# A streaming encoder layer on eight cores: own-frame queries moved into the loading of the key frames, fused scaling, paired small products, and another order around the outputs

## The chip, the cores and the metric

The kernel runs on the 8 cores of one Trainium2 chip. Every core runs the same program on its own data, without talking to the others. The time of a run is that of the slowest core, in microseconds (us). The kernel before takes 345.42 us (median of 3 runs, 344.32 to 347.62).

## What is computed

One step of an encoder layer for a prompt of 512 frames and a sample of 64 frames that has 128 frames of past, model width 1024. Cut to what matters here:

```python
xn = rmsnorm(x, attn_pre_norm)
h = xn @ w_in
(g_q, g_k, g_v, g_low, g_r, a_q, a_k, a_v, i_q, i_k, i_w, gate_logits) = jnp.split(h, splits, axis=-1)
log_a = jax.nn.log_sigmoid((g_low @ w_gla_gate_up + b_gla_gate).astype(jnp.float32)) / GLA_GATE_TAU
gla_o, gla_s = gla_recurrence(...)                 # 4 heads, S_t = diag(a_t) S_{t-1} + k_t^T v_t
gla_o = rmsnorm(gla_o, gla_head_norm) * jax.nn.silu(g_r)
dots = jnp.einsum('bqhd,bld->bqhl', q_idx, kidx_all)           # 4 index heads of 64
index_score = jnp.einsum('bqh,bqhl->bql', w_idx * IDX_SCALE, jax.nn.relu(dots))
_, sel = lax.top_k(index_score, topk)              # 128 keys per query, block-causal
# dsa_o: softmax attention over the selected keys, 8 heads of 64, 2 key heads
mixed = (gate_a * (gla_o @ w_branch_gla) + gate_b * (dsa_o @ w_branch_dsa)) @ w_out
x = x + rmsnorm(mixed, attn_post_norm)
f, conv_new = conv_ffn(rmsnorm(x, ffn_pre_norm), conv_prev, w_up, conv_w, conv_b, w_down)
x = x + rmsnorm(f, ffn_post_norm)
```

## The kernel before

Seven cores share the prompt and one has the sample. Each core owns 128 frames (two of them a halo) and computes keys and values for all 512 key frames of its stream; it repeats the work on the keys instead of exchanging it. Frames lie feature-major: `xg` holds 8 tiles of 128 features by 128 own frames and 512 key frames.

**Exact products from fast ones.** Where float32 accuracy is wanted at the faster rate, a float32 value is split into a high part, rounded to the type `fp32r` (by ScalarE, helper `hi`), and the rest (by VectorE, helper `lo`, a subtraction). A product is then three: high by high, high by low, low by high. `xg_hi` and `xg_lo` are the frames, `row_hi` (six slots) and `panels_lo` (in place, in the weight slots) the weights. Plain float32 products leave two records each in the trace.

**Weights** come as one stream of panels of 1 MiB (16 units of 128x128) in the order of `UNIT_COUNTS`. SP's queue issues them one after another into four slots (seven later), each as soon as the panel that was in the slot is used up; a wait of SP holds all panels behind it. ScalarE's, VectorE's and TensorE's instructions run in the order in which they are written, with semaphores between the engines: `open_bank` waits until the readers of one of eight PSUM banks are through (`FILLS` lists who uses a bank in turn), `close_bank` tells that it is full.

**The order on TensorE** up to 110 us: warm-up products (`warm`); the own frames' sum of squares (`ssq_own`); `low_own` (gate's low-rank part) and `iq` (index queries) of the own frames; `il` for the key frames (index keys and low-rank part in one product), in plain float32, as the frames come in; the key frames' sum of squares (`ssq`); `iw` (weights of the index heads); then one key block of 24 products after another (`keys_of`: 16 with the high weights, 8 with the low ones): gk0, the four `dots{h}` of the index, gk1 to gk3, the gates' `z{h}` and `z_own`, ak, av; the queries aq and gq (`project`) and gr (`whole`); transposes (`vt`, `kt{j}`), the attention logits, and the sums over the key frames with `x_rows_hi`, `x_rows_lo` (`x_sums`).

**Beside it** ScalarE squares the frames, and VectorE multiplies them with the gain `gpre` in place (`gained`), ScalarE makes `xg_hi`, VectorE `xg_lo`. VectorE scales the keys (`keys_of_head`), adds up the index score from `relus`, and finds the 128 largest of 512 in 16 rounds (`rounds`). After that come the gates: `zb` (all earlier frames) and `zo` (own frames) are masked and summed along the frames, and the keys `kp` and `gk` are weighted with them. POOL loads the masks, the cache, the rows of the key frames and the state, each after a wait of its own.

**Around the outputs**: after the `gv` rows, which also finish the state sums `s0`, `s1`, TensorE does `pv` (attention output), `o0`, `o1` (own GLA outputs; these need `s_mid`, made by VectorE from the sums), the rows of `wb` on `dsa_hi`, `dsa_lo`, the transposes `gt` of the gated GLA output `gla`, the rows of `wa` on `gla_hi`, `gla_lo`, and the rows of `out`. In all of these, `split` takes a weight row, two halves of 512 columns, high and low.

Of the kernel before, what the change touches and what calls it, by code (L numbers as in the profile page):

```python
# [19 lines left out]
F32 = mybir.dt.float32  # L20
F32R = mybir.dt.float32r
# [19 lines left out]
HALO = CW - 1  # L41
N = P
# [7 lines left out]
WARM_UP = 12  # L50
# [4 lines left out]
BIG, TAKEN = 1.0e30, -3.4e38  # L55

# [3 lines left out]
UNIT_COUNTS = [("il", KD), ("iq", 2 * KD), ("gk", GH * KD), ("ak", KD), ("av", KD), ("aq", 4 * KD), ("gq", GH * KD),  # L60
# [10 lines left out]
for j in range(PANELS):  # L71
# [10 lines left out]
SECTIONS = [(name, dict(UNIT_COUNTS)[name] // ROW) for name in ("gk", "ak", "av", "ga", "gb", "gv", "wb", "wa", "out", "down")]  # L82
# [3 lines left out]
ROW_ENDS = {ROW0["gk"] + h: f"gk{h}" for h in range(GH)} | {ROW0[name]: name for name in ("ak", "av")}  # L86
ROW_ENDS |= {ROW0[name] + c - 1: name + "1" for name, c in SECTIONS if name not in ("gk", "ak", "av")}
# [14 lines left out]
FILLS = [("il", 2, 1), ("ssq_own", 0, 1), ("low_own", 3, 1), ("iq", 4, 1), ("iw", 5, 1), ("ssq", 1, 1),  # L102
# [18 lines left out]
def build_program(nc):  # L121
# [20 lines left out]
    with ExitStack() as ctx:  # L142
# [52 lines left out]
        kp = at("kp", [P, GH, GSEQ], r_k)  # L195
# [109 lines left out]
        def _(sp):  # L305
# [70 lines left out]
        def _(act):  # L376
# [57 lines left out]
            for k in range(KD):  # L434
                frames_hi(k)
# [114 lines left out]
            for g in range(KVH):  # L550
                attended(g)
# [925 lines left out]
```

## Time and profile before

| | kernel before |
|---|---|
| median of 3 runs | 345.42 us |
| the profiled execution | 345.25 us |
| its span, first to last instruction of the slowest core (core 1) | 343.5 us |
| spans of the eight cores | 337.2 to 343.5 us |
| TensorE busy | 323.3 us (94%) |
| weight loads of TensorE | 264.7 us (77%) |
| VectorE busy | 239.1 us (70%) |
| ScalarE busy | 173.1 us (50%) |
| DMA | 81.97 MB, mean 239 GB/s |

The profile follows the slowest core. Engines: PE is TensorE (PEld its weight loads), DVE VectorE, ACT ScalarE, POOL GpSimd, SP the queue that issues weights. The chain of work that ended last is followed back from the last instruction: each piece has its start, its length, the engine, what it wrote and the line. A timeline row has start, busy time, engine, line, operation, output from inputs with shapes, the count, and in brackets the idle time before it and what ended it. A window row has the busy time of each engine with its number of instructions, then TensorE's granted clock (1.00 is 2.4 GHz, 0.50 is 1.2 GHz), the share of time in which the DMA engines were busy, and their rate. A row of DMA issues has what was moved, the queue, the count, the size and the us from issue to landing. `slot` is any weight slot, `ps` any PSUM bank.

### The profile page before, as it was taken

What the parts mean: (1) busy time and instruction counts of PE and PEld (TensorE: products, weight loads), DVE (VectorE), ACT (ScalarE), POOL (GpSimd) and SP (SyncE); (2) the same over time, 40 slices, a digit from 0 to 9 for tenths busy, and PEclk for the clock granted to TensorE, in tenths of its full rate; (3) what the DMA queues carried; (4) which work ended last, traced back from release to release, by engine and by line L of the source; (5) the groups of instructions that cost most, each with busy time, mean ns of one, the idle gap of its engine ahead of it and who ended that gap; (6) DMA issues with size and microseconds to landing.
All of it is one profiled execution on the core that took longest, in us unless ns stands there. A gap on an engine that the chain in (4) does not pass through costs nothing.

```text
span 343.5 us, 4808 instructions; the slowest of 8 cores (337.2 to 343.5 us)
## 1 busy us (share of the span) xinstructions
PE 323.3 (94%) x1850; PEld 264.7 (77%) x1850; DVE 239.1 (70%) x415; ACT 173.1 (50%) x288; POOL 15.8 (5%) x44
## 2 busy tenths in 40 slices
PE   6799999999999999999997898899999999999993
PEld 5747587789647678669984676589999999997882
DVE  2279899999927888668117698745555565589983
ACT  2079410913515884576276675353324333568942
POOL 1030000000100000000001000000001000030000
PEclk9696999899999999999999999999999999999997
DMA  6999913037996006997739678678999999989901
GB/s 156 302 324 327 338 56 124 1 122 248 291 321 244 0 0 210 293 324 277 235 115 323 208 257 253 266 253 276 337 341 332 343 335 358 328 285 324 347 10 61
DMA packets 14167, 81.97 MB, mean 239 GB/s; under 512 B 1616, under 2 KB 2912, under 8 KB 5312
## 3 DMA queue, kind: packets, MB, share of 16 engines
q1 hardware_dynamic: 12512, 75.20, 66.1%
q0 software_dynamic: 1488, 6.45, 5.4%
q8 instruction: 15, 0.25, 0.3%
q14 instruction: 8, 0.07, 0.1%
q10 hardware_dynamic: 144, 0.01, 0.0%
HBM read 79.86 MB, written 1.79 MB: 238 GB/s over the span
## 4 chain that ended last, share of the span: by engine, by line
PE 73%; DMA 10%; DVE 9%; ACT 5%; issue 1%; SPq 1%; DVEq 0%; ACTq 0%
PE ps L1035 27%; DMA xg<-x_keys_t 5%; PE ps L1075 5%; DMA slot<-weights 5%; PE ps L1070 5%; PE ps L1071 4%; PE ps L1049 4%; PE ps L1109 4%; DVE slot_lo L649 4%; PE ps L1051 4%; PE ps L1055 3%; PE ps L1271 3%; PE ps L1277 3%; ACT row_hi L412 2%; PE ps L1168 1%
## 5 line engine op out<-in xcount | busy, mean ns | idle before, releaser
L649 DVE TENSOR_TENSOR slot_lo<-slot,row_hi 128x1024 fp32r<-128x1024 f32 x72 | 84.6, 1219 | 25.1 <-ACT row_hi L412 25.0
L412 ACT ACTIVATE row_hi<-slot 128x1024 fp32r<-128x1024 f32 x72 | 72.1, 1053 | 18.4 <-DMA slot<-weights 15.3
L1035 PE MATMUL ps<-x1t,slot 128*128 128x128 f32 x704 | 79.0, 275 | 0.0
L1035 PEld LDWEIGHTS ps<-x1t,slot 128*128 128x128 f32 x704 | 78.8, 192 | 0.1
L618 ACT ACTIVATE hc<-hbuf,small_sb 128x128 f32<-128x128 f32 x44 | 18.2, 484 | 22.9 <-DVE hbuf L967 22.9
L1049 PE MATMUL ps<-xg_hi,row_hi 128*128 128x512 f32 x48 | 21.7, 453 | 0.0
L977 DVE SCALAR_TENSOR_TENSOR hc<-hbuf,small_sb,hc 128x128 f32<-128x128 f32 x44 | 12.5, 345 | 12.8 <-ACT hc L618 12.8
L1051 PE MATMUL ps<-xg_lo,row_hi 128*128 128x512 f32 x48 | 21.3, 445 | 0.0
L1035 PEld LDWEIGHTS ps<-xn,slot 128*128 128x128 f32 x160 | 18.6, 196 | 0.1
L1035 PE MATMUL ps<-xn,slot 128*128 128x128 f32 x160 | 18.6, 279 | 0.0
L649 DVE TENSOR_TENSOR hbuf<-ps,root_row 128x512 f32<-128x512 f32 x11 | 7.6, 691 | 11.4 <-PE ps L1035 11.4
L603 ACT ACTIVATE hc<-hc 128x256 f32<-128x256 f32 x11 | 4.6, 417 | 20.8 <-DVE hc L982 20.8
L1070 PE MATMUL ps<-row_hi,u_hi 128*128 128x512 f32 x36 | 14.1, 393 | 0.0
L1071 PE MATMUL ps<-row_hi,u_lo 128*128 128x512 f32 x36 | 14.0, 390 | 0.0
L1109 PE MATMUL ps<-slot,xn 128*128 128x512 f32 x32 | 13.9, 592 | 0.0
L1049 PEld LDWEIGHTS ps<-xg_hi,row_hi 128*128 128x128 f32 x48 | 10.7, 223 | 3.3 <-issue 0.8
L1070 PE MATMUL ps<-row_hi,xn_hi 128*128 128x512 f32 x32 | 13.0, 405 | 0.2 <-ACT row_hi L412 0.2
L982 DVE SCALAR_TENSOR_TENSOR hc<-hbuf,small_sb,hc 128x128 f32<-128x128 f32 x44 | 12.5, 348 | 0.4
L1071 PE MATMUL ps<-row_hi,xn_lo 128*128 128x512 f32 x32 | 12.5, 392 | 0.0
L1051 PEld LDWEIGHTS ps<-xg_lo,row_hi 128*128 128x128 f32 x48 | 10.6, 221 | 2.4
L1055 PE MATMUL ps<-xg_hi,slot_lo 128*128 128x512 f32 x48 | 11.9, 390 | 0.0
L1075 PE MATMUL ps<-slot_lo,u_hi 128*128 128x512 f32 x36 | 11.3, 394 | 0.6 <-DVE slot_lo L649 0.6
(261 smaller groups left out, 573.1 us busy)
## 6 DMA issues: line engine op xcount, KB each, us to landing
slot<-weights SPq DMA_DIRECT2D x68, 1024.0 KB, 8.0
xg<-x_keys_t SPq DMA_DIRECT2D x4, 512.0 KB, 16.1
x_rows_sb<-x_rows POOLq DMA_DIRECT2D x1, 1536.0 KB, 20.0
gains_sb<-gains POOLq DMA_DIRECT2D x2, 512.0 KB, 8.0
cache_sb<-cache POOLq DMA_DIRECT2D x1, 768.0 KB, 12.6
small_sb<-small SPq DMA_DIRECT2D x1, 730.5 KB, 18.6
xg<-x_own_t SPq DMA_DIRECT2D x2, 256.0 KB, 4.6
s_in<-state POOLq DMA_DIRECT2D x1, 512.0 KB, 5.2
```

Of the source, the lines that this page charges most:

```text
L412: nc.scalar.activation(row_hi[:, r % HI_SLOTS, :], panels[slot][:, c], ACT.Copy).then_inc(sem("hi_made"), 1)
L618: ins = nc.scalar.activation(hc[:, i % 2, c, :], hbuf[:, i % 2, c, HALO:], ACT.Identity, scale=sm("cw2")[:, b:b + 1], bias=sm("cb")[:, b:b ...
L649: return nc.vector.tensor_tensor(out, a, b, op)
L977: ins = nc.vector.scalar_tensor_tensor(out=hc[:, i % 2, c, :], in0=h[:, c, 1:1 + N], scalar=sm("cw1")[:, b:b + 1], in1=hc[:, i % 2, c, :], ...
L1035: ins = pe.matmul(ps[:, BANK[name], w * c:w * c + w], unit(un), x(i), start=(i == 0), stop=(i == k - 1))
L1049: pe.matmul(bank(fill), w, xg_hi[:, k, frames], start=(k == 0), stop=False)
L1051: pe.matmul(bank(fill), w, xg_lo[:, k, frames], start=False, stop=False)
L1055: ins = pe.matmul(bank(fill), w, xg_hi[:, k, frames], start=False, stop=(k == KD - 1))
L1070: pe.matmul(bank(f"{name}{q}"), x_hi[:, k, :], w, start=(k == 0), stop=False)
L1071: pe.matmul(bank(f"{name}{q}"), x_lo[:, k, :], w, start=False, stop=False)
L1075: ins = pe.matmul(bank(f"{name}{q}"), x_hi[:, k, :], w, start=False, stop=(k == rows - 1))
L1109: ins = pe.matmul(bank(f"{name}{q}"), x(k), unit(u_ + 4 * q, n=4), start=(k == 0), stop=(k == KD - 1))
```

## The change

1. **Own-frame queries early.** In the weight stream iq comes first, then il, then aq; TensorE does iq, low_own and all of aq before il. `WARM_UP` goes from 12 to 20 products, and 6 more stand ahead of iq. SP issues the small constants after panels 2 and 3.
2. **Frames scaled while split.** The pass `gained` is gone; the gain is the scale of ScalarE's `xg_hi` and of VectorE's `xg_lo`. il is now computed from the split parts, as the key blocks are. iw is part of low_own's product and is turned by one transpose.
3. **Paired products.** The index keys get a copy on the upper 64 rows (`il_high`, by ScalarE), and the low-rank rows stand twice (from row 64 and from row 96), so that two dots or two z products lie on different rows of the array. The dots go between the high and the low part of gk1, z0 and z1 into gk3, z_own into ak.
4. **Masks as a gate row.** A seventeenth row of the low-rank part holds a large number where a frame is masked; POOL loads it (`masked`, three transfers of one row). The multiplications of `zb` and `zo` with masks are gone. Key scales (`rst`) are turned by three small products and applied when `krem` is split; ScalarE copies the key banks (`gkp`) instead of VectorE scaling them.
5. **Around the outputs.** wb's rows are split after the state sums on VectorE, and after `v_own` on ScalarE; the transposes `gt` go ahead of wb's last row.

TensorE at the start of the program; before, with panels as `slot0` to `slot3`, `xn` the own frames, `xg` all frames:

```order
L1128 MATMUL ps<-ones_51 128x128 x12
L1136 MATMUL ps<-sqo_113,ones_51 128x128
L1141 MATMUL ps<-xn_93,slot0_128 80x128 x8
L1035 MATMUL ps<-xn_93,slot0_128 128x128 x8
L1035 MATMUL ps<-xn_93,slot1_129 128x128 x8
L1148 MATMUL ps<-xg_52,slot0_128 80x512 x8
L1154 MATMUL ps<-sq_66,ones_51 128x512
L1159 MATMUL ps<-small_sb_50,xn_93 128x4 x8
L1049 MATMUL ps<-xg_hi_54,row_hi_49 128x512
```

The same place in the changed program:

```order
L1152 MATMUL ps<-ones_51 128x128 x20
L1160 MATMUL ps<-sqo_113,ones_51 128x128
L1152 MATMUL ps<-ones_51 128x128 x6
L1048 MATMUL ps<-xn_94,slot0_129 128x128 x16
L1167 MATMUL ps<-xn_94,slot1_130 112x128 x8
L1048 MATMUL ps<-xn_94,slot1_130 128x128 x8
L1048 MATMUL ps<-xn_94,slot2_131 128x128 x16
L1048 MATMUL ps<-xn_94,slot3_132 128x128 x8
L1178 MATMUL ps<-xg_hi_54,row_hi_49 128x512
L1179 MATMUL ps<-xg_hi_54,slot1_lo_137 128x512
```

Thirty-two products of aq, from panels 1, 2 and 3, now stand ahead of the first product with the key frames, which is one of split parts.

VectorE around the outputs; before (the first row is the last subtraction of wb's rows, the two behind `gla` are wa's):

```order
L649 TENSOR_TENSOR slot_lo<-slot_130,row_hi 128x1024
L649 TENSOR_TENSOR s_in<-ps,s_in 128x512 x2
L845 TENSOR_SCALAR s_mid<-s_in,cols 128x256 x4
L649 TENSOR_TENSOR dsa_lo<-ps,dsa_hi 64x512 x2
L861 SCALAR_TENSOR_TENSOR gla<-ps,stats,silu 128x256 x4
L649 TENSOR_TENSOR slot_lo<-slot_130,row_hi 128x1024
L649 TENSOR_TENSOR slot_lo<-slot_131,row_hi 128x1024
L649 TENSOR_TENSOR gla_lo<-ps,gla_hi 128x512 x2
```

The same place in the changed program:

```order
L670 TENSOR_TENSOR s_in<-ps,s_in 128x512 x2
L855 TENSOR_SCALAR s_mid<-s_in,cols 128x256 x4
L670 TENSOR_TENSOR slot_lo<-slot_129,row_hi 128x1024
L670 TENSOR_TENSOR slot_lo<-slot_130,row_hi 128x1024
L670 TENSOR_TENSOR dsa_lo<-ps,dsa_hi 64x512 x2
L670 TENSOR_TENSOR slot_lo<-slot_130,row_hi 128x1024
L873 SCALAR_TENSOR_TENSOR gla<-ps,stats,silu 128x256 x4
L670 TENSOR_TENSOR slot_lo<-slot_131,row_hi 128x1024 x2
L670 TENSOR_TENSOR gla_lo<-ps,gla_hi 128x512 x2
```

wb's subtractions have moved behind `s_mid`, two ahead of `dsa_lo`, one behind it, and the last, with wa's first, behind `gla`.

The diff, cut to its core:

```diff
-WARM_UP = 12
+WARM_UP, WARM_AGAIN = 20, 6
...
-UNIT_COUNTS = [("il", KD), ("iq", 2 * KD), ("gk", GH * KD), ("ak", KD), ("av", KD), ("aq", 4 * KD), ("gq", GH * KD),
+UNIT_COUNTS = [("iq", 2 * KD), ("il", KD), ("aq", 4 * KD), ("gk", GH * KD), ("ak", KD), ("av", KD), ("gq", GH * KD),
...
-    cache_d = dram("cache", [P, 3, SEQ])
+    cache_d = dram("cache", [P, 3, PAST])
...
-            sp.dma_start(small[:, SMALL_FIRST:], small_d[:, SMALL_FIRST:]).then_inc(sem("small_loaded"), 16)
             for j in range(2, PANELS):
+                if j == 4:
+                    sp.dma_start(small[:, SMALL_FIRST:], small_d[:, SMALL_FIRST:]).then_inc(sem("small_loaded"), 16)
...
+            filled(pool, "aq")
...
-            filled(pool, "ssq_own")
+            filled(pool, "iw")
+            pool.dma_start(low_own[LOW_AT[0] + RANK:LOW_AT[0] + GATE_ROWS, :], masked_d[:, GSEQ:]).then_inc(sem("masked_loaded"), 16)
+            pool.wait_ge(sem("kidx_ready"), 1)
+            for at_row in LOW_AT:
+                pool.dma_start(il[at_row + RANK:at_row + GATE_ROWS, 0:GSEQ], masked_d[:, 0:GSEQ]).then_inc(sem("masked_loaded"), 16)
...
+            hi("il", 0, 1)
             for q in range(4):
+                if q == 3:
+                    hi("gk", 0, 1)
                 act.wait_ge(sem(f"xt{q}_loaded"), 16)
                 nc.scalar.activation(sq[:, 2 * q:2 * q + 2, :], xg[:, 2 * q:2 * q + 2, N:], ACT.Square, scale=D ** -0.5).then_inc(sem("sq_ready"), 1)
-            for k in range(KD):
-                frames_hi(k)
-            hi("gk", 0, 1)
+                for k in (2 * q, 2 * q + 1):
+                    nc.scalar.activation(xg_hi[:, k, :], xg[:, k, :], ACT.Copy, scale=sm("gpre")[:, k:k + 1]).then_inc(sem("xg_hi_made"), 1)
+            inverse_root(rs[:, :], "ssq", SEQ, sem("rs_ready"))
...
+            filled(act, "aq")
+            nc.scalar.activation(aq[:, :, :], blocks("aq"), ACT.Copy).then_inc(emptied("aq"), 1)
+            hi("gk", 1, GH)
             act.wait_ge(sem("xn_ready"), 2)
             nc.scalar.activation(xn_hi[:, :, :], xn[:, :, :], ACT.Copy).then_inc(sem("xn_hi_made"), 1)
...
+            act.wait_ge(sem("kidx_ready"), 1)
+            nc.scalar.activation(il_high[ID:2 * ID, :], il[0:ID, :], ACT.Copy).then_inc(sem("il_high_ready"), 1)
...
+            def keys_of_head(h):
+
+                filled(act, f"gk{h}")
+                nc.scalar.activation(gkp[:, h, :], bank(f"gk{h}"), ACT.Copy).then_inc(emptied(f"gk{h}"), 1)
...
-            hi("wb", 0, 4)
             logs_and_exps()
             for q in range(2):
                 filled(act, f"gv{q}")
                 nc.scalar.activation(v_own[:, 512 * q:512 * q + 512], ps[0:N, BANK[f"gv{q}"], :], ACT.Copy).then_inc(emptied(f"gv{q}"), 1)
+            hi("wb", 0, 2)
             for g in range(KVH):
                 attended(g)
+            hi("wb", 2, 3)
...
+            def frames_lo(k):
+
+                dve.wait_ge(sem("xg_hi_made"), k + 1)
+                nc.vector.scalar_tensor_tensor(out=xg_lo[:, k, :], in0=xg[:, k, :], scalar=sm("gpre")[:, k:k + 1],
+                                               in1=xg_hi[:, k, :].bitcast(F32), op0=ALU.mult, op1=ALU.subtract).then_inc(sem("xg_lo_made"), 1)
...
-            link(tt(zb[:, :, :], zb[:, :, :], prefix[:, :].unsqueeze(1).to_broadcast([P, GH, GSEQ]), ALU.mult))
...
-            lo("wb", 0, 4)
...
+            lo("wb", 0, 2)
...
+            lo("wb", 2, 3)
...
-            lo("wa", 0, 2)
+            lo("wb", 3, 4)
+            lo("wa", 0, 1)
...
+            warm("iq", WARM_AGAIN)
+
+            project("iq", UNIT0["iq"], 2, own, wait=lambda k: pe.wait_ge(sem("xn_ready"), k // 4 + 1))
...
+            project("aq", UNIT0["aq"], 4, own)
...
+            open_bank("il")
+            slot, c = row_slot(ROW0["il"])
+            pe.wait_ge(sem("hi_made"), 1)
+            lo_made(pe, ROW0["il"])
             for k in range(KD):
-                pe.wait_ge(sem("xg_ready"), k + 1)
-                ins = pe.matmul(ps[0:ID + RANK, BANK["il"], :], unit(UNIT0["il"] + k, width=ID + RANK), xg[:, k, N:], start=(k == 0), stop=(k == KD - 1))
-                if k < KD - 1:
-                    ins.then_inc(sem("il_products"), 1)
-            close_bank("il", ins)
+                pe.wait_ge(sem("xg_hi_made"), k + 1)
+                pe.matmul(bank("il"), row_hi[:, 0, P * k:P * k + P], xg_hi[:, k, N:], start=(k == 0), stop=False)
+                pe.matmul(bank("il"), panels_lo[slot][:, c.start + P * k:c.start + P * k + P], xg_hi[:, k, N:], start=False, stop=False)
             pe.wait_ge(sem("sq_summed"), 1)
             open_bank("ssq")
             close_bank("ssq", pe.matmul(bank("ssq", SEQ), ones[:, :], sq[:, 0, :], start=True, stop=True))
+            for k in range(KD):
+                xg_lo_made(pe, k)
+                ins = pe.matmul(bank("il"), row_hi[:, 0, P * k:P * k + P], xg_lo[:, k, N:], start=False, stop=(k == KD - 1))
+            close_bank("il", ins)
...
+            def index_dots():
+                emptied_by(pe, "iq", 1)
+                pe.wait_ge(sem("il_high_ready"), 1)
+                for h in range(IH):
+                    keys = (il if h % 2 == 0 else il_high)[ID * (h % 2):ID * (h % 2) + ID, :]
+                    open_bank(f"dots{h}")
+                    close_bank(f"dots{h}", pe.matmul(ps[0:N, BANK[f"dots{h}"], :], iq[ID * (h % 2):ID * (h % 2) + ID, h // 2, :], keys, start=True, stop=True))
...
+            recurrent, attended = slice(0, N + GSEQ), slice(N, N + SEQ)
+            keys_of("gk", 0, recurrent)
+            keys_of("gk", 1, recurrent, between=index_dots)
+            key_scales()
+            pe.wait_ge(sem("masked_loaded"), 48)
+            keys_of("gk", 2, recurrent)
+            keys_of("gk", 3, recurrent, between=lambda: decays(0, 1))
+            decays(2, 3)
+            keys_of("ak", 0, attended, between=own_decays)
+            keys_of("av", 0, attended)
...
+            def turn_gated(k):
+                if k == 3:
+                    for q in range(2):
+                        emptied_by(pe, f"o{q}", 2)
+                        turn_blocks("gt", gla[:, :, :].rearrange("t h v -> t (h v)"), q, 4)
+            split("wb", dsa_hi, dsa_lo, wait=turn_gated)
```

## Rows read from the trace of the kernel before

**Rows 1.** Chain that ended last, up to 110 us: start, us, engine, tile, line.

```profile
29.99 0.63 PE ps L1049
...
38.45 3.63 PE ps L1168 x8
...
56.85 1.81 PE ps L1055 x8
58.66 2.77 PE ps L1176 x8
61.44 0.89 PE ps L1179 x8
...
67.79 1.84 PE ps L1055 x8
...
75.07 14.29 PE ps L1035 x128
...
103.10 0.44 PE ps L1192 x4
...
107.54 0.43 PE ps L1210
```

**Rows 2.** Windows: busy us of five engines, PEclk, DMA share, GB/s.

```profile
14.00:16.00 2.00, 2.00 (x13) 2.00 (x13) 0.00 (x0) 0.00 (x0) 0.00 (x0) 0.62 0.93 277
30.00:32.00 2.00, 2.00 (x5) 1.61 (x6) 2.00 (x4) 1.95 (x6) 0.00 (x0) 0.50 0.93 329
```

**Rows 3.** Timeline of TensorE: low_own, il, and four attention logits.

```profile
11.16 3.67 PE L1141 MATMUL ps<-xn,slot 128*80 128x128 f32 x16 [2.36 <-DMA slot<-weights]
18.94 7.09 PE L1148 MATMUL ps<-xg,slot 128*80 128x512 f32 x16
...
116.47 1.99 PE L1204 MATMUL ps<-ak,aq_sb 64*128 64x512 f32 x8
```

**Rows 4.** Timeline of SP's queue: panels 2 to 6, issued from 7.12 us.

```profile
7.12 46.46 SPq L328 DMA_DIRECT2D slot<-weights  x5
```

**Rows 5.** DMA issues near 6.6, 7.3, 26 (two), and after 36 us.

```profile
small_sb<-small SPq DMA_DIRECT2D x1, 730.5 KB, 18.6
...
slot<-weights SPq DMA_DIRECT2D x1, 1024.0 KB, 21.6
...
slot<-weights SPq DMA_DIRECT2D x1, 1024.0 KB, 13.4
...
x_rows_sb<-x_rows POOLq DMA_DIRECT2D x1, 1536.0 KB, 20.0
...
slot<-weights SPq DMA_DIRECT2D x2, 1024.0 KB, 6.7
```

**Rows 6.** Timeline of VectorE, 40 to 110 us.

```profile
41.77 3.11 DVE L725 SCALAR_TENSOR_TENSOR score<-relus,iw_sb,score 128x512 f32<-128x512 f32 x4
...
48.16 0.55 DVE L649 TENSOR_TENSOR kp<-ps,rs 128x384 f32<-128x384 f32 x1
...
76.43 1.76 DVE L649 TENSOR_TENSOR zb<-zb,prefix 128x1536 f32<-128x1536 f32 x1
...
93.09 3.49 DVE L649 TENSOR_TENSOR x_rows_lo<-x_rows_sb,x_rows_hi 128x1024 fp32r<-128x1024 f32 x3
104.81 1.89 DVE L649 TENSOR_TENSOR krem_lo<-ps,krem_hi 128x512 fp32r<-128x512 f32 x3 [8.23 <-ACT krem_hi L505]
```

**Rows 7.** Timeline of TensorE around the outputs: pv, first o product, wa.

```profile
179.63 3.65 PE L1292 MATMUL ps<-pt,v_rows 128*64 128x512 f32 x16
185.08 0.67 PE L1305 MATMUL ps<-v_own,scm 128*128 128x256 f32 x2 [1.80 <-DVE s_mid L845]
...
196.87 0.47 PE L1070 MATMUL ps<-row_hi,gla_hi 128*128 128x512 f32 x1 [1.62 <-DVE gla_lo L649]
```

**Rows 8.** Timeline of VectorE around the outputs: splitting wb's rows, then wa's.

```profile
178.65 4.63 DVE L649 TENSOR_TENSOR slot_lo<-slot,row_hi 128x1024 fp32r<-128x1024 f32 x4 [13.07 <-ACT row_hi L412]
...
200.39 6.89 DVE L649 TENSOR_TENSOR slot_lo<-slot,row_hi 128x1024 fp32r<-128x1024 f32 x6
```

More of the change, by code:

```diff
@@ L1056, in keys_of @@
                 close_bank(fill, ins)
+            def keys_of(name, row, frames, between=lambda: None):
+                keys_of_hi(name, row, frames)
+                between()
+                keys_of_lo(name, row, frames)
             def split(name, x_hi, x_lo, wait=lambda k: None, late=0, in_late=lambda k: None):
@@ L1173, in _ @@
-            emptied_by(pe, "low_own", 1)
-            for h in range(GH):
-                open_bank(f"z{h}")
-                close_bank(f"z{h}", pe.matmul(bank(f"z{h}", GSEQ), sm("w_gate_up")[low, DK * h:DK * h + DK], il[low, 0:GSEQ], start=True, stop=True))
-            open_bank("z_own")
-            for h in range(GH):
-                ins = pe.matmul(blocks("z_own")[:, h, :], sm("w_gate_up")[low, DK * h:DK * h + DK], low_own[low, :], start=True, stop=True)
-            close_bank("z_own", ins)
@@ new lines, in low_rows, with decays, own_decays @@
+            def low_rows(h):
+                return slice(LOW_AT[h % 2], LOW_AT[h % 2] + GATE_ROWS)
+            def decays(*heads):
+                for h in heads:
+                    open_bank(f"z{h}")
+                    close_bank(f"z{h}", pe.matmul(bank(f"z{h}", GSEQ), sm("w_gate_up")[low_rows(h), DK * h:DK * h + DK], il[low_rows(h), 0:GSEQ],
+                                                  start=True, stop=True))
+            def own_decays():
+                open_bank("z_own")
+                for h in range(GH):
+                    ins = pe.matmul(blocks("z_own")[:, h, :], sm("w_gate_up")[low_rows(0), DK * h:DK * h + DK], low_own[low_rows(0), :],
+                                    start=True, stop=True)
+                close_bank("z_own", ins)
@@ new lines, in key_scales @@
+            def key_scales():
+                pe.wait_ge(sem("rs2_ready"), 1)
+                open_bank("rst")
+                for j in range(GT):
+                    ins = pe.matmul(bank("rst")[:, 4 * j:4 * j + 4], prefix[0:1, P * j:P * j + P], ones[0:1, 0:4], start=True, stop=True)
+                close_bank("rst", ins)
+            recurrent, attended = slice(0, N + GSEQ), slice(N, N + SEQ)
+            keys_of("gk", 0, recurrent)
+            keys_of("gk", 1, recurrent, between=index_dots)
@@ L1425 @@
         x_keys = np.zeros((SEQ, D), np.float32)
-        cache = np.zeros((P, 3, SEQ), np.float32)
+        cache = np.zeros((P, 3, PAST), np.float32)
         state = np.zeros((P, GH, DV), np.float32)
@@ L1453 @@
                      "x_own_t": feature_major(x_own), "x_own": x_own, "gains": gains,
-                     "prefix_mask": prefix, "admit": admit, "cache": cache, "state": state})
+                     "prefix_mask": prefix, "masked": masked.astype(np.float32), "admit": admit, "cache": cache, "state": state})
     nc = bacc.Bacc("TRN2", target_bir_lowering=False, num_devices=CORES)
```

192 lines of the change are left out of this document (86 added, 106 removed), and 4 rows, old and new, of the table FILLS.

## The prediction

> **What bounds the kernel now.** I read four views in this order: the chain of work that ended last, the windows with the granted clock, the timelines of the engines, and the DMA issues. The chain is TensorE almost throughout. From 29.99 us on it goes through one key block after another (gk0 to gk3, ak, av), the two query projections aq and gq, and gr, and reaches the transposes at 103.10 and the products with x_rows at 107.54 [rows 1]. So the first 107 us are a queue of matmuls, and what is to be seen there is when the queue starts (29.99) and how long it is (73.1 us to 103.10).
>
> Two prices come from that chain at full clock: the 64 products of aq and gq leave 128 records in 14.29 us, 0.112 each; eight products of 512 columns take 1.81, 0.227 each, so a key block of 24 takes 5.43. The clock is not always full. It stood at half in 30 to 32, and in 14 to 16 it averaged 0.62, that is, it came back at about 15.5 [rows 2]. TensorE had run without a break since 11.16 [rows 3], 4.4 us. At half rate those first 16 records took 3.67, or 0.229 each.
>
> VectorE is a second chain beside the first. It takes the scores at 41.77, runs the top-k rounds, and is through with x_rows_lo at 96.58; krem_lo then waits 8.23 us for TensorE's transposes [rows 6]. So VectorE has about 8 us of slack, and no more.
>
> **The change, opening.** Before, the il products (18.94 to 26.03) ran at the pace at which the key frames came in [rows 3] and cost nothing. Afterwards the 64 records of aq stand ahead of them. The first 16 of these use panel 1, already in; the other 48 need panels 2 and 3, which SP issues behind the key frames. Panel 2 was issued at 7.12 [rows 4] and landed 21.6 us later, at 28.7 [rows 5]. It moves ahead of the small file, 730.5 KB, which is 2.3 us at the 329 GB/s of 30 to 32 [rows 2]: 26.4. POOL's cache transfer shrinks to a quarter (576 KB less, at most 1.8 us), and admit and x_rows are issued later. I take 26.0, bounds 24.6 and 28.7. The small file, then behind panels 2 and 3, is first read at 39.9 and has time.
>
> From 11.16 TensorE has 32 records of iq, 16 of low_own and 16 of aq, 7.2 us at full clock; it idles from 18.4 to 26.0. That idling also covers whatever the longer warm-up delays. As in the opening, I expect half clock when panel 2 comes: 48 records at 0.112 are 5.4, and 4.4 us at half rate lose 2.2 more. aq ends at 33.6. Then il, now exposed: 16 products with xg_hi, 3.6 (37.2); the sum of squares, two records of 512 columns, 0.9 (38.1); 8 products with xg_lo, 1.8 (39.9); one transpose, 0.1. **gk0 starts at 40.0 instead of 29.99: +10.0.** ScalarE and VectorE split the frames in the meantime; the last pair waits for gk0's split and so for panel 3, some 3 us behind panel 2, and its xg_hi, wanted last at 36.7, comes near 34 by my estimate.
>
> What becomes shorter behind it, all from [rows 1, 3]:
> - gk0 took 8.46, mostly at half clock, now 5.43: -3.0. TensorE has then been busy for 14 us.
> - The four dots took 3.63 one after another. Laid on the two halves of the rows, as the logits are, four take 1.99 (116.47): -1.6.
> - The four z products took 2.77; in pairs I take half: -1.4.
> - ak took 7.30 (62.33 to 69.63), part of it at half clock behind the sixteen-row z products; with those cut up between key blocks, 5.43: -1.9.
> - aq is gone from the queue: half of 14.29, -7.15.
> - Three one-row products turn the key scales: six records at no more than 0.112, +0.7.
>
> The sum is 10.0 + 0.7 - 3.0 - 1.6 - 1.4 - 1.9 - 7.15 = **-4.3**.
>
> VectorE must agree. The scores now start after gk0 and two thirds of gk1 (40.0 + 5.43 + 3.6 = 49.1), one pair of dots (1.0) and one 128x512 read of PSUM (0.6, from krem_lo's 1.89 for three): 50.7, which is 8.9 later than 41.77. Behind that go three key scalings (0.55 each with a shorter one beside it, 0.7 together: -2.1), the prefix mask (-1.76) and the own mask (a 128x512 operation, 3.11/4: -0.8). The new 128x512 product of gk (+0.8) and the shorter cache additions cancel. x_rows_lo ends 4.3 later, at 100.9, and krem_lo (2.2, with a scale) at 103.1. So the products with x_rows can start at 103.2 by either chain, 4.3 before 107.54. The slack is used up: a faster TensorE alone would give nothing more.
>
> Waits are new too. The dots wait for il_high, which ScalarE makes behind gk3's split, and so behind panel 5; SP sends that when il closes (39.9). At 6.7 [rows 5] it lands at 46.6; two passes of 128x1024 and one of 512, for which I take VectorE's 1.15, 1.15 [rows 8] and 0.6, end at 49.5, as TensorE comes (49.1). The second half of gk1, gk2 and the scores stand behind. Before gk2 TensorE also waits for three one-row mask transfers; they go out near 41 and are wanted at 53.6. POOL's later loads (admit, x_rows, state) are hidden by the top-k rounds, which run some 25 us before anything after them is read. ScalarE's key copies (0.6 each) lie under key blocks of 5.43; without that cover each would delay a bank by 0.6.
>
> **Around the outputs.** VectorE's four subtractions for wb, 4.63 us [rows 8], go from ahead of s_in and s_mid to behind them. The o products, at 185.08 after a wait for s_mid, can then start when pv ends, 179.63 + 3.65 = 183.3 [rows 7]: -1.8. The transposes of gla go ahead of wb's last row, which covers the 1.62 us that wa waited for gla_lo [rows 7]; by that, wa would start 3.4 to 3.6 earlier. But VectorE sets wa's end: its subtractions come at 1.15 each [rows 8], and now seven instead of six of them follow gla_lo. So of 3.4 one row is given back: **-2.2**. Bounds: -0.6 (the o products' 1.8 less that row) and -3.6.
>
> From there to the end TensorE's queue is the same, and panels are requested by rows used, so both savings move rigidly. The profiled execution was 345.25 us (span 343.5 and 1.75 around it), 0.17 under the median: 345.42 - 4.3 - 2.2 = **338.9**.
>
> Against the clock term: the row shows half rate for 4.4 us of work, then full. The Trainium skill ("TensorE: Matmul & The Clock Gate", HAM oscillation) says that a matmul stream which waits for DMA is throttled again in each wait and begins the next burst slow, which speaks against placing aq behind panel 2. With all of aq's second burst slow the loss is 5.4 instead of 2.2, and the time 342.1.
>
> **The rivals.**
> 1. *The opening gives little.* All 48 records at half clock cost 3.2 more on both chains, 342.1; with panel 2 a microsecond later, 343.1. Panel 5 at the 13.4 us of the panel that had POOL's loads beside it [rows 5] would cost 6.3 there, 345. For it: half clock reached into gk0 before [rows 2], and the slowest of eight cores counts. Against: panel 5 has been going for about 2 us when x_rows is issued.
> 2. *The opening gives more.* The clock stays up through the wait (-2.2) and panel 2 comes at 24.6 (-1.4): 335.3. For it: a longer warm-up; against: 7.6 us of idling.
> 3. *Slower: the mask transfers hold gk2.* They run on POOL's queue beside panels. With the 20.0 of x_rows [rows 5] they land at 61, 7.4 too late: 346.3. Above 19 us the kernel is slower than before, at 23 us by 1%: 349. Against: they are a few KB and ahead of x_rows.
> 4. *The pairs don't overlap.* dots and z keep their length, +3.0: 341.9. Against: the logits row.
>
> The skill ("DMA: Bandwidth & Descriptors", Issuing engines are not separate DMA queues) says that transfers of all issuers run on the same sixteen engines and interleave. Panel 2's 21.6 agrees; by the rule panel 5, at half the rate beside x_rows, lands up to 3.2 later, and the time would be 342.1.
>
> **How the numbers follow.** The forecast (337 to 341.5) has 0.50, the second rival 0.19, the first 0.20, the fourth 0.05, slower cases 0.06. About 1% is what a measurement here can tell from no change. Faster by more, under 342.0: forecast, second rival and most of the fourth, 0.72. Within 1%: the first and the rest of the fourth, 0.22. Slower: 0.06. The range for 8 in 10 goes from 335.0 (second rival) to 343.2 (first).
>
> **What would show it.** Right: aq's records in two groups, the second starting near 26 at half rate; gk0 near 40 and each key block 5.4; dots near 2; scores near 50.7; x_rows' products near 103, krem_lo just ahead of them with hardly a wait; o products straight behind pv; wa's last rows waiting for slot_lo. Wrong: gk0 after 43, a wait of TensorE ahead of the dots or of gk2, half clock after 40, or an earlier front whose gain is gone by the outputs.

## The result, and the profile after

The changed kernel took 342.54 us (median of nine runs) beside 345.52 for the kernel before on the same chip; the ratio is 0.9916, with a 95% interval of 0.9888 to 0.9943. That is 2.9 us less, where 6.5 were forecast: the time lies inside the stated range, and the change within 1%. One of the nine runs, and two of the nine of the kernel before, were 4 to 6% longer; the ratio is of the others. The profiled execution was 342.89 us (span 340.8, core 1 the slowest, with core 4 beside it).

The chain of work that ended last, kernel after; it answers to [rows 1] (columns: start, us, engine, tile, line):

```profile
40.23 0.43 PE ps L1061
44.14 1.86 PE ps L1073 x8
49.72 1.05 issue
50.77 1.99 PE ps L1202 x8
52.76 2.07 PE ps L1073 x8
55.58 0.43 PE ps L1061
59.49 1.87 PE ps L1073 x8
65.08 0.84 PE ps L1212 x4
65.92 2.05 PE ps L1073 x8
67.98 0.84 PE ps L1212 x4
72.75 1.08 PE ps L1219 x8
73.83 2.06 PE ps L1073 x8
...
102.33 0.44 PE ps L1248 x4
104.08 2.85 PE ps L1260 x8
106.93 0.43 PE ps L1266
```

gk0 starts at 40.23, where it was expected. But the transposes start at 102.33 rather than 98.8 (103.10 less 4.3), and the products with x_rows (L1266) at 106.93 rather than 103.2: 0.6 us earlier than before (107.54), not 4.3. Two things stand between: a wait of 1.05 ahead of the dots (L1202), and longer products. The last eight products of a key block (L1073) take 1.86 or 1.87 where they took 1.81 [rows 1], and 2.05 to 2.07 where other products stand in front of them. In the changed kernel L1061 and L1063 are a key block's first sixteen products, L1202 the dots, L1228 the key scales, L1212 the z products and L1219 z_own.

TensorE's timeline around the wait for panel 2, and windows with the granted clock (PE busy first, PEclk third from the end), kernel after:

```profile
15.88 1.95 PE L1048 MATMUL ps<-xn,slot 128*128 128x128 f32 x16
25.24 8.37 PE L1048 MATMUL ps<-xn,slot 128*128 128x128 f32 x48 [7.41 <-DMA slot<-weights]
33.36 0.48 PE L1178 MATMUL ps<-xg_hi,row_hi 128*128 128x512 f32 x1
```

```profile
22.00:24.00 2.00, 0.00 (x0) 0.00 (x0) 2.00 (x3) 2.00 (x3) 0.93 (x2) 0.50 0.97 307
28.00:30.00 2.00, 2.00 (x11) 2.00 (x11) 0.00 (x0) 1.24 (x2) 0.00 (x0) 0.50 1.00 333
30.00:32.00 2.00, 2.00 (x16) 2.00 (x16) 1.18 (x2) 2.00 (x3) 0.00 (x0) 0.74 0.85 329
62.00:64.00 2.00, 2.00 (x11) 1.60 (x10) 1.90 (x6) 0.94 (x1) 0.00 (x0) 1.00 0.78 229
64.00:66.00 2.00, 2.00 (x10) 0.99 (x9) 1.91 (x4) 0.00 (x0) 0.00 (x0) 1.00 0.70 295
```

aq comes in two groups, the second at 25.24, after 7.41 us of idling in which the clock fell to half; it was at half until about 31, and not again behind the z products (64 to 66).

ScalarE's and VectorE's timelines, kernel after (the VectorE rows answer to [rows 6]):

```profile
48.01 1.06 ACT L424 ACTIVATE row_hi<-slot 128x1024 fp32r<-128x1024 f32 x1 [5.77 <-DMA slot<-weights]
50.04 0.63 ACT L457 ACTIVATE il_high<-il 64x512 f32<-64x512 f32 x1
```

```profile
52.63 3.11 DVE L740 SCALAR_TENSOR_TENSOR score<-relus,iw_sb,score 128x512 f32<-128x512 f32 x4 [2.30 <-ACT relus L463]
...
99.36 3.49 DVE L670 TENSOR_TENSOR x_rows_lo<-x_rows_sb,x_rows_hi 128x1024 fp32r<-128x1024 f32 x3
104.15 2.07 DVE L793 SCALAR_TENSOR_TENSOR krem_lo<-ps,rst,krem_hi 128x512 fp32r<-128x512 f32 x3 [1.30 <-ACT krem_hi L524]
```

Panel 5 is in at 48.0, 8 us after il closed, not 6.7; so il_high ends at 50.67. krem_lo still waits 1.30 behind TensorE's transposes (8.23 before): TensorE sets the front, with VectorE at most 1.3 us ahead of it.

Around the outputs, TensorE's timeline; it answers to [rows 7]:

```profile
179.11 3.65 PE L1348 MATMUL ps<-pt,v_rows 128*64 128x512 f32 x16
182.69 0.70 PE L1361 MATMUL ps<-v_own,scm 128*128 128x256 f32 x2
...
193.10 0.47 PE L1094 MATMUL ps<-row_hi,gla_hi 128*128 128x512 f32 x1 [0.22 <-ACT row_hi L424]
```

o follows pv without a wait (1.80 before), wa waits 0.22 (1.62 before). Behind that the chain of work that ended last runs through VectorE's subtractions for wa, as forecast:

```profile
193.15 1.96 DVE slot_lo L670 x2
...
197.84 5.26 DVE slot_lo L670 x5
...
203.43 1.22 DVE slot_lo L670
```

In the mean of the eight cores, counted from the start of pv, o comes 1.87 us earlier than before, wa's first product 3.24, and the transposes behind wa's end 2.10: 1.14 are given back on the way.

One core is not enough here. From each core's timeline:

| core | 0 | 1 | 2 | 3 | 4 | 5 | 6 | 7 | mean |
|---|---|---|---|---|---|---|---|---|---|
| products with x_rows start, before | 102.45 | 107.47 | 104.93 | 105.45 | 104.69 | 107.76 | 106.09 | 107.78 | 105.8 |
| after | 104.55 | 106.86 | 106.61 | 104.34 | 105.95 | 103.45 | 105.58 | 103.77 | 105.1 |
| gk0 starts, after | 38.90 | 40.16 | 41.02 | 38.71 | 40.25 | 37.87 | 39.99 | 38.20 | 39.4 |
| from gk0 to x_rows, after | 65.65 | 66.70 | 65.59 | 65.63 | 65.70 | 65.58 | 65.59 | 65.57 | 65.8 |

In the kernel before, the granted clock of core 0 stayed full from 16.4 us to the last microseconds; this core is 2.1 us later there now. Cores 1, 5 and 7 were at half near gk0, and all but core 0 were at half for a while between 58 and 68 us, near ak. One window of core 2 of the kernel before:

```profile
60.00:62.00 2.00, 2.00 (x6) 1.52 (x6) 1.93 (x4) 1.89 (x6) 0.00 (x0) 0.50 0.00 0
```

Only cores 5 and 7 gained much, 4.3 and 4.0 us; core 1, which had also lost clock twice, gained 0.6: its gk0 comes 2 us later than theirs, and it waits ahead of the dots. Behind gk0 the queue is 65.6 to 65.7 us long on seven cores, where the prediction had 63.2 (40.0 to 103.2); core 1 has the wait of 1.05 on top.

### The profile page after: what moved, and what is told of

Read it like the earlier page. It is cut to its first block, busy times and chain, and to the rows that moved or that the text cites. A ratio compares the mean times of both kernels' runs of the same rounds, so it can differ in the third digit from the quotient of the medians.

```text
span 340.8 us, 4842 instructions; the slowest of 8 cores (337.4 to 340.8 us)
## 1 busy us (share of the span) xinstructions
PE 320.8 (94%) x1877; PEld 265.2 (78%) x1877; DVE 232.5 (68%) x399; ACT 176.7 (52%) x292; POOL 17.1 (5%) x47
## 4 chain that ended last, share of the span: by engine, by line
PE 75%; DVE 9%; DMA 8%; ACT 3%; issue 2%; SPq 1%; DVEq 0%; ACTq 0%
PE ps L1048 28%; DMA slot<-weights 8%; DVE slot_lo L670 6%; PE ps L1099 4%; PE ps L1133 4%; PE ps L1094 4%; PE ps L1095 4%; PE ps L1073 3%; PE ps L1061 3%; PE ps L1327 3%; PE ps L1063 3%; PE ps L1333 3%; ACT row_hi L424 2%; PE ps L1348 1%; PE ps L1120 1%
## 5 line engine op out<-in xcount | busy, mean ns | idle before, releaser
L670 DVE TENSOR_TENSOR slot_lo<-slot,row_hi 128x1024 fp32r<-128x1024 f32 x73 | 85.9, 1219 | 17.2 <-ACT row_hi L424 17.0
L424 ACT ACTIVATE row_hi<-slot 128x1024 fp32r<-128x1024 f32 x73 | 73.4, 1052 | 32.7 <-DMA slot<-weights 30.6
L1048 PE MATMUL ps<-xn,slot 128*128 128x128 f32 x160 | 21.5, 301 | 7.7 <-DMA slot<-weights 7.4
L1048 PEld LDWEIGHTS ps<-xn,slot 128*128 128x128 f32 x160 | 21.0, 216 | 8.1 <-DMA slot<-weights 7.6
L1061 PE MATMUL ps<-xg_hi,row_hi 128*128 128x512 f32 x48 | 19.2, 401 | 0.0
L1063 PE MATMUL ps<-xg_lo,row_hi 128*128 128x512 f32 x48 | 18.9, 395 | 0.0
L1094 PE MATMUL ps<-row_hi,u_hi 128*128 128x512 f32 x36 | 14.3, 397 | 0.0
L670 DVE TENSOR_TENSOR sq<-sq 128x512 f32<-128x512 f32 x7 | 4.7, 689 | 11.5 <-ACT sq L442 11.4
L1073 PE MATMUL ps<-xg_hi,slot_lo 128*128 128x512 f32 x48 | 12.5, 401 | 0.0
L1133 PEld LDWEIGHTS ps<-slot,xn 128*128 128x128 f32 x32 | 6.0, 190 | 7.2 <-issue 7.2
```

The lines of the kernel that those rows point to most:

```text
L424: nc.scalar.activation(row_hi[:, r % HI_SLOTS, :], panels[slot][:, c], ACT.Copy).then_inc(sem("hi_made"), 1)
L670: return nc.vector.tensor_tensor(out, a, b, op)
L1048: ins = pe.matmul(ps[:, BANK[name], w * c:w * c + w], unit(un), x(i), start=(i == 0), stop=(i == k - 1))
L1061: pe.matmul(bank(fill), w, xg_hi[:, k, frames], start=(k == 0), stop=False)
L1063: pe.matmul(bank(fill), w, xg_lo[:, k, frames], start=False, stop=False)
L1073: ins = pe.matmul(bank(fill), w, xg_hi[:, k, frames], start=False, stop=(k == KD - 1))
```

## The experiments

Each was timed in five rounds against the kernel before. To compare across chips, the column of us is the ratio times 345.52. An interval is about 1 us wide to either side, so most neighbours in the table overlap; where they do, the traces carry the reading.

| kernel | ratio [95%] | us |
|---|---|---|
| changed kernel | 0.9916 [0.9888, 0.9943] | 342.6 |
| e1, gk3's split later | 0.9910 [0.9877, 0.9944] | 342.4 |
| e2, TensorE kept busy ahead of panel 2 | 0.9871 [0.9828, 0.9913] | 341.1 |
| e3, aq behind av | 0.9891 [0.9849, 0.9933] | 341.8 |
| e4, addresses of before | 0.9861 [0.9827, 0.9895] | 340.7 |
| e5, kernel before, 128 bytes further | 1.0044 [1.0012, 1.0075] | 347.0 |
| e6, changed kernel, 128 bytes further | 0.9876 [0.9844, 0.9908] | 341.2 |
| e7, order around the outputs undone | 0.9976 [0.9949, 1.0004] | 344.7 |
| e8, e2 and e4 together | 0.9834 [0.9800, 0.9868] | 339.8 |
| e9, e6 with z in one block | 0.9868 [0.9831, 0.9905] | 341.0 |
| e10, e6 with the dots one after another | 0.9897 [0.9864, 0.9931] | 342.0 |

**e1: the wait ahead of the dots.**

```diff
-            hi("gk", 1, GH)
+            hi("gk", 1, GH - 1)
...
             keys_of_head(0)
+            hi("gk", GH - 1, GH)
...
-            lo("gk", 1, GH)
+            lo("gk", 1, GH - 1)
...
+            lo("gk", GH - 1, GH)
             rounds(2)
```

> The changed kernel, but the split of gk3 on ScalarE and VectorE goes behind the scores, so that il_high no longer stands behind panel 5. Theory 'queue': only core 1 (1.05 us) and core 4 (0.1) waited ahead of the dots for that; on every core the dots now come 9.5 us after gk0, the slowest core gains about 1 us and the next slowest (core 2, which had no such wait) then sets the time: 341.7 to 342.4 us. Theory 'panel 5': the whole miss of the front hangs on this wait, all cores gain 1.5 us or more: 341 or less. If the split of gk3 is then late for gk3 itself (TensorE waits ahead of it), nothing is gained.

The wait went: on all eight cores the dots start 9.5 us behind gk0. Nothing was gained, since gk3's subtraction now stands behind the scores. VectorE's timeline of the slowest core (7):

```profile
52.24 3.12 DVE L741 SCALAR_TENSOR_TENSOR score<-relus,iw_sb,score 128x512 f32<-128x512 f32 x4 [6.95 <-ACT relus L463]
100.13 3.49 DVE L671 TENSOR_TENSOR x_rows_lo<-x_rows_sb,x_rows_hi 128x1024 fp32r<-128x1024 f32 x3
104.12 2.07 DVE L795 SCALAR_TENSOR_TENSOR krem_lo<-ps,rst,krem_hi 128x512 fp32r<-128x512 f32 x3 [0.50 <-ACT krem_hi L525]
```

krem_lo waits only 0.50, and the products with x_rows come 5.07 us behind the transposes instead of 4.69: VectorE's chain is the bound there. So in the changed kernel that wait was one core's microsecond, not the cause.

**e2: TensorE kept busy while it waits for panel 2.**

```diff
-            project("aq", UNIT0["aq"], 4, own)
+            project("aq", UNIT0["aq"], 4, own, after=lambda c: warm("gk0", 30 if c == 0 else 0))
```

(project calls after(c) when the products of column block c are issued.)

> The changed kernel with 30 products of ones (0.22 us each at full clock, 6.7 us) into a bank not yet in use, between aq's first eight products and the wait for panel 2. Theory 'clock': aq's last 48 records take 5.4 to 6 us instead of 7.0 to 8.4, gk0 starts 1 to 3 us earlier on each core, and since the products with x_rows stand 65.6 us behind gk0 on seven of eight cores, all of it reaches the end: 340 to 341.5 us. Theory 'VectorE': its chain of top-k rounds holds x_rows_lo, gk0 moves but the products with x_rows don't: 342.5. Theory 'clock falls anyway': no change in the 48 records, 342.5, or slower by up to 0.5 where the extra products end after panel 2 is in.

TensorE's timeline of its slowest core (4), and a window of it:

```profile
18.41 6.86 PE L1153 MATMUL ps<-ones 128*128 128x128 f32 x60
25.97 5.63 PE L1048 MATMUL ps<-xn,slot 128*128 128x128 f32 x48 [0.70 <-DMA slot<-weights]
```

```profile
26.00:28.00 2.00, 2.00 (x18) 2.00 (x19) 0.44 (x1) 0.00 (x0) 0.00 (x0) 1.00 0.93 311
```

From the warm-up to the last microseconds the granted clock stayed full on all eight cores. The 48 records take 5.5 to 5.8 us rather than 7.0 to 8.4, gk0 starts at 37.2 in the mean rather than 39.4, and the products with x_rows at 102.9 rather than 105.1: the 2.2 that the prediction gave for the clock, carried through one for one. By the ratios (0.9871 against 0.9916, intervals that overlap) the time fell by 1.6 us. The Trainium skill ("TensorE: Matmul & The Clock Gate", HAM oscillation) says that a stream which waits for DMA comes back slow after each wait; the two traces agree, with 8.37 us for the records after an idle wait and 5.63 after a busy one.

**e3: aq back behind av.**

```diff
-UNIT_COUNTS = [("iq", 2 * KD), ("il", KD), ("aq", 4 * KD), ("gk", GH * KD), ("ak", KD), ("av", KD), ("gq", GH * KD),
+UNIT_COUNTS = [("iq", 2 * KD), ("il", KD), ("gk", GH * KD), ("ak", KD), ("av", KD), ("aq", 4 * KD), ("gq", GH * KD),
...
-            project("aq", UNIT0["aq"], 4, own)
...
+            project("aq", UNIT0["aq"], 4, own)
             project("gq", UNIT0["gq"], 4, own)
```

(The stream of panels and ScalarE's copy of aq follow, and POOL's loads behind the cache wait for low_own instead of aq.)

> The changed kernel with aq back behind av (products, panels and ScalarE's copy), everything else of the change kept. By the prediction's terms the early place costs 10.0 at gk0 and gives 7.15 of aq and 3.0 of clock, so it should be worth about nothing: 342.5 plus or minus 1, gk0 near 31 and x_rows' products near 107 again. Theory 'early place pays' (the half clock of gk0 and of ak comes back without it): 344 to 345.5. Theory 'early place costs' (gk0 comes 9 to 10 us earlier, the clock stays up, only 7.15 of aq is added): 340 to 341.

gk0 starts at 31.4 to 33.2, the products with x_rows at 105.1 in the mean, as in the changed kernel to 0.1. So the part that gives the change its name, the early place of aq, is worth nothing by itself: gk0 comes 7.1 us later for it (39.4 for 32.3 in the mean), and aq's 7.15 leave the queue. The prediction's terms gave the same (10.0 less 3.0 of clock, less 7.15), but not for its reasons: here too the granted clock is full on every core from 26.9 us on, through gk0 and ak, so the clock terms of both need no early aq, and gk0 comes 3.2 us later than before (32.3 for 29.1 in the mean) by the other edits alone. It does cost VectorE's slack: here x_rows_lo ends at 93.0 to 94.8, some 8 us ahead of need, and in the changed kernel at 99.5 to 102.9.

**e4: the addresses of before.** The change takes own_mask and w_iw out of the small constants, 160 columns, so every buffer behind them moved down by 640 bytes per partition, and the new 48-byte tile moved some of them up by 64.

```diff
-        small = tile("small_sb", [P, SMALL_W])
+        small = at("small_sb", [P, SMALL_W], room(SMALL_W + N + KD * IH))
...
-        rst = tile("rst", [P, GT, 4])
...
         stats = tile("stats", [N, 2 * GH + 12])
+        rst = tile("rst", [P, GT, 4])
```

> The changed kernel with its on-chip buffers back at the addresses that they had before (640 bytes of padding behind the small constants, the new 48-byte tile at the end). In the kernel before, the 512-column products of gk2, gk3, av and of the down stage followed each other at 0.227 us; in the changed kernel at 0.232. Theory 'addresses': 0.227 is back in gk2, gk3, av and in down, 0.7 us in the front and 0.6 in the down stage come back: 341 to 341.5 us. Theory 'order of the work': no change of the intervals, 342.5.

Padding was added and a 48-byte tile moved, nothing else, and the kernel became 1.9 us faster (0.9861; its interval and the changed kernel's overlap a little). The key products are back at 0.228 apart and the down stage too, and the products with x_rows come 64.9 us behind gk0 rather than 65.6 on the cores that don't wait ahead of the dots. This was the largest surprise, so it was tried from both sides.

**e5 and e6: 128 bytes.** In the kernel before, the frames' buffers xg, xg_hi, xg_lo and later u_hi start 128 bytes past a multiple of 256, as the row splits and the panels do; 640 is two and a half times 256, so in the changed kernel they start at a multiple. One and the same edit was made to the kernel before (e5, which takes it to a multiple) and to the changed kernel (e6, which takes it away from one):

```diff
-        small = tile("small_sb", [P, SMALL_W])
+        small = at("small_sb", [P, SMALL_W], room(SMALL_W + 32))
```

> The kernel before with nothing but 128 bytes of padding behind the small constants, so that the frames, xg_hi, xg_lo and u_hi start at a multiple of 256 bytes, as in the changed kernel, and not 128 past one, as do the row splits and the panels. Theory 'addresses': the products of gk2, gk3, av and down go from 0.227 to 0.232 here too, the kernel before becomes 1 to 2 us slower, ratio 1.003 to 1.006, and what the change is worth without its shift is 1.4% rather than 0.8%. Theory 'something else in e4' (the place of the new tile): ratio 1.000 plus or minus 0.002, intervals 0.227.

> The changed kernel with 128 bytes of padding behind the small constants and nothing else: the frames and their splits start 128 bytes past a multiple of 256 again, though not at the addresses of before, and the buffers behind the new tile stay shifted by 64. Theory 'place within 256 bytes': intervals 0.227 to 0.228 as in e4, 340.8 to 341.5 us. Theory 'exact addresses' or 'the buffers behind the new tile': 0.232 stays, 342.5.

The chains of work that ended last, the last eight products of key blocks, e5 and then e6:

```profile
49.24 1.87 PE ps L1055 x8
54.84 1.87 PE ps L1055 x8
72.99 1.86 PE ps L1055 x8
```

```profile
43.77 1.81 PE ps L1073 x8
58.26 1.81 PE ps L1073 x8
78.02 1.81 PE ps L1073 x8
```

The kernel before got slower by 0.44% (1.5 us), with an interval that leaves 1 out, the changed one faster by 0.4% (1.4 us; its interval and the changed kernel's overlap a little), and in the traces 1.81 and 1.87 changed places. So the place within 256 bytes decides, not the exact address and not the new tile; what was tried for the frames are multiples of 256 and places 128 past one, two addresses of each. The padding moves every buffer behind the small constants, not the frames alone.

**e7: the order around the outputs undone** (all three engines' lists as before, the edit is the reverse of that part of the diff above; on VectorE):

```diff
             lo("gv", 0, KD)
+            lo("wb", 0, 4)
...
-            lo("wb", 0, 2)
...
-            lo("wb", 2, 3)
...
-            lo("wb", 3, 4)
-            lo("wa", 0, 1)
+            lo("wa", 0, 2)
...
```

> The changed kernel with the order around the outputs as it was before (wb's four rows split ahead of s_in and s_mid, wa's first two ahead of gla's, gla's transposes behind wb). Theory 'outputs 2.2' of the prediction: o comes 1.8 us later behind pv, wa's end 2.2 later, 344.7 us, ratio 0.998. Theory 'outputs gave little, the rest of the gain is the front's': 342.5 to 343.5. Theory 'outputs 3.6' (the upper bound): 346.

0.9976 against 0.9916, with intervals that don't meet: the outputs are worth 0.6%, 2.1 us, where 2.2 were forecast. TensorE's timeline of its slowest core (7) has both old waits back:

```profile
183.28 0.67 PE L1357 MATMUL ps<-v_own,scm 128*128 128x256 f32 x2 [1.80 <-DVE s_mid L854]
...
195.07 0.48 PE L1090 MATMUL ps<-row_hi,gla_hi 128*128 128x512 f32 x1 [1.62 <-DVE gla_lo L668]
```

**e8: e2 and e4 together.**

> The changed kernel with the addresses of e4 and the 30 extra products of e2 together. If both add up: gk0 near 37, x_rows' products 64.9 behind it (near 102), 339 to 340 us, ratio 0.981 to 0.983. If VectorE's chain, which was 0.8 us ahead of TensorE in e4, holds the front: no better than 340.5.

339.8 us by its ratio of 0.9834 (339.55 measured), the fastest of all: gk0 at 36.2 to 37.8, the products with x_rows at 101.1 to 103.8. It takes 1.7% off the kernel before, twice what the change alone does, and its interval is clear of the changed kernel's. On its two slowest cores (6 and 5) the wait ahead of the dots is there again, with 0.5 and 1.0 us; e1's edit was not tried on this kernel.

**e9: z in one block again,** on the kernel of e6.

```diff
-            keys_of("gk", 3, recurrent, between=lambda: decays(0, 1))
-            decays(2, 3)
-            keys_of("ak", 0, attended, between=own_decays)
+            keys_of("gk", 3, recurrent)
+            decays(0, 1, 2, 3)
+            own_decays()
+            keys_of("ak", 0, attended)
```

> The kernel of e6 with the z products in one block behind gk3 and z_own behind them, as before, not cut up between the thirds of the key blocks (the pairs of row groups stay). Theory 'cutting up keeps the clock': the half clock near 63 is back on most cores, ak loses up to 1.9 us, ratio 0.991 to 0.993. Theory 'pairs keep the clock' (the small-row stretch is now 2.8 us rather than 3.7): full clock, and gk3's and ak's last eight products are 1.81 again rather than 2.04 and 1.95: 0.3 us faster than e6, ratio 0.986 to 0.988.

Both theories were half right. On cores 1, 3, 4 and 5 the half clock is back, for 3.4 us somewhere between 66.6 and 72.6. The chain of work that ended last on core 5, the slowest:

```profile
63.57 1.81 PE ps L1073 x8
65.38 1.49 PE ps L1212 x8
66.87 0.88 PE ps L1219 x8
...
69.28 0.43 PE ps L1061
...
73.20 1.81 PE ps L1073 x8
```

On the other four it stayed full. And in one block the z products are shorter: on core 0, start to start, gk3, the z products and ak together take 13.5 us, and cut up as in e6 14.3. So cutting up costs 0.8 us and saves 1.6 on the cores where the clock would fall. On the four with full clock most of the 0.8 is lost again, as VectorE's chain becomes the bound: krem_lo waits only 0.50, and the products with x_rows come 5.2 us behind the transposes rather than 4.69. By the ratios e9 and e6 are alike (0.9868 and 0.9876).

**e10: the dots one after another,** on the kernel of e6 (iq copied for each head onto the same 64 rows, no il_high).

```diff
-                    keys = (il if h % 2 == 0 else il_high)[ID * (h % 2):ID * (h % 2) + ID, :]
...
-                    close_bank(f"dots{h}", pe.matmul(ps[0:N, BANK[f"dots{h}"], :], iq[ID * (h % 2):ID * (h % 2) + ID, h // 2, :], keys, start=True, stop=True))
+                    close_bank(f"dots{h}", pe.matmul(ps[0:N, BANK[f"dots{h}"], :], iq[:, h, :], il[0:ID, :], start=True, stop=True))
```

> The kernel of e6 with the index products on the same 64 rows again (iq copied for each head, no il_high): the pairing of the dots alone is undone. Theory 'pairs overlap, 1.6': dots 3.6 us instead of 1.92, everything behind 1.7 later, ratio 0.992 to 0.993. Rival 4 of the prediction ('pairs don't overlap'): dots as long as in e6, no change. Theory 'slack': VectorE or the wait for panel 5 covers it, less than 0.7 us.

```profile
49.71 3.63 PE ps L1202 x8
53.33 2.07 PE ps L1074 x8
```

(Chain of work that ended last, e10.) 3.63 instead of 1.99: the pairs do overlap. From the first dot to the transposes of av it is now 52.7 us on core 0, and 50.9 in e6: the whole 1.7 comes through. The fourth rival falls for the dots, and e9's 1.39 for the z products. By the ratios it is 0.7 us, inside their intervals; without il_high there is also no wait ahead of the dots, which took 0.5 on the slowest core of e6.

## Why the prediction was wrong where it was

**The step that failed is the price of a key block, "a key block of 24 takes 5.43", at full clock.** It took one row's 1.81 for eight products [rows 1] as a constant of the engine. The sum brings gk0 and ak down to this price and leaves gk1, gk2, gk3 and av at what they took before, 32.9 us for the six. On core 0, start to start, they take 34.6. Of these 1.7 us, 0.7 is the 128 bytes (e8, core 0: 33.9), which the diff of the constants' table brought about and nobody would look for there. The other 1.0 is the price of going between products of different shape, in e8 1.94 to 2.04 for 1.81 in the last eight behind dots, z and z_own, and 3.72 to 3.85 for 3.63 in the first sixteen of all blocks but av. The change goes between shapes more often than the kernel before.

**Smaller terms of the same sum,** start to start. z was to take half of 2.69: in one block it does (1.39, e9), in two pieces it took 1.68. z_own takes 1.08 for 0.98. From the transposes to x_rows it is 4.69 for 4.54. Dots (1.99 for 2.0) and the one-row products (0.76 for 0.7) were right. Together with the blocks that is the way from 63.2 to 65.6.

**The start of gk0** was right at 40.2 for 40.0 by luck, two errors that cancel: panel 2 came at 25.2 (26.0 forecast), and half clock lasted for 5.8 us of work, not 4.4.

**The wait ahead of the dots** was forecast as 0.4 (49.5 against 49.1), which the sum leaves out, and was 1.05 on core 1, at most 0.1 elsewhere, by panel 5's 8 us in place of 6.7. By the same figures the first rival's 13.4 us for panel 5 would cost 7.1 (53.3 and 2.9 more, against 49.1), not 6.3. The Trainium skill ("DMA: Bandwidth & Descriptors", Issuing engines are not separate DMA queues) says that all issuers' transfers interleave on the same engines; the row of 48.01 agrees in direction, with 1.3 of the 3.2 us that the prediction worked out as the most.

**The tie of the two chains.** VectorE's x_rows_lo ended at 102.85 (100.9 forecast): a tie was right to 1.3 us, and both chains came late together, since both hang on gk0 and gk1. e1 shows how little slack was left.

**The gain of clock was credited to the whole kernel.** Both terms, 3.0 at gk0 and 1.9 at ak, were read on core 1. Five of the eight cores had no half clock near gk0, and core 0 had none near ak either, so they had less to gain. The mean over the cores moved by 0.7 us only, and the slowest by 0.9 (107.78 to 106.86): once the worst cores gain, the next set the time.

**The outputs** were right, term by term: 2.1 (e7) for 2.2, o 1.87 earlier for 1.8, wa 3.24 for 3.4 to 3.6, and 1.14 given back at VectorE's subtractions for one row of 1.15. That both savings move rigidly to the end did not hold: the up stage starts 3.3 us earlier on core 1, the end of down comes 2.75 earlier. down's rows take 1.40 instead of 1.36, and from its first product to the end of the span it is 37.55 us in the mean of the cores, 37.0 before; most of it is again the addresses (37.2 in e4).

The sum of it: 2.1 from the outputs (e7), less 1.5 for the addresses (e5, e6), leaves 2.3 of the measured 2.9 to the front's own edits, where 4.3 were forecast. That 2.3 is a difference of numbers with intervals of a microsecond; the traces say 1.4, the 0.7 by which the mean over the cores moved and the 0.7 that the addresses took from it. The time came out where the first rival had it (342.1 to 343.1), but not by its cause: its half clock was there in part, and the late panel 2 was not. The masks (third rival) never held gk2: they landed about 8 us after their issue at 40.5 to 42.5, and gk2 started at 55.58 without a wait.

Left open is why the place of a buffer costs TensorE time, and which of its operands it is. Not every product follows: those with x_rows stay at 0.230 to 0.232 apart in before, after and e4 to e6, though krem_hi and x_rows_hi too start 128 bytes past one before, and down in e6 comes to 0.2284, not 0.2276. And a multiple of 256 is not the only slow place: the products of ga and gb with xn_hi and xn_lo are 228.5 and 228.4 ns apart in the mean of all cores where these two buffers start 128 bytes past one (before, e4), 229.5 at 64 past one (after), 232.4 at a multiple (e5), and 233.3 at 192 past one (e6).

## What to carry to other kernels

A table of constants that shrinks moves every buffer behind it: list the start addresses before and after, and time the change with what moved padded back, before the change itself is judged. Price a matmul by the rows of the very place where it will stand, since the same eight products cost 1.81, 1.87 or 2.05 us here, and price a clock gain by what the other cores lose, not the slowest alone. Where TensorE must wait several microseconds for a panel, as 7.4 here, products into an idle bank can be worth more (2.2 us at x_rows, e2) than the work that was moved there to fill the time (nothing, e3).

## What the runs showed of the hardware

Where the buffers start within 256 bytes changes the pace of 512-column products of split values by 2%. Distances between the starts of neighbouring products, in ns, on core 1 (mean over those under 260, all behind 40 us):

| | before | e5 (before, shifted) | after | e6 (after, shifted) | e4 |
|---|---|---|---|---|---|
| key products | 228.0 | 233.1 | 232.4 | 227.5 | 227.8 |
| down | 227.6 | 232.3 | 232.6 | 228.4 | 227.6 |

The plain float32 products of gq and gr do not care: gq's 64 records of 128 columns take 7.14 us in after, e4 and e6 (half of the 14.29 of aq and gq in before and e5), and gr's 32 records of 512 columns 13.73 or 13.74 in all five.

Products of one shape go faster than a mixture: the same eight products take 1.81 us behind their like and 1.94 to 2.04 behind dots, z and z_own (e8, core 0).

And 30 products of ones, 6.9 us of work of no use, brought the products with x_rows 2.2 us forward in the mean of the cores, and the time down by 1.6 us (its interval overlaps the changed kernel's).
